# A projection's 48 weight tiles in a new order, their second parts made on VectorE instead of GpSimd

### What is the reference?

```python
h = rms_norm(x, norm1_g) * (1 + sc1) + sh1
z = h @ w_in
q, k, v, iq, ik, iw, zr, ga, gr = jnp.split(z, IN_SPLITS, axis=-1)
attn = dsa_sparse_attention(hs(q), hs(k), hs(v), iq.reshape(B, S, IDX_HEADS, IDX_DIM), ik, iw, rel_bias)
rw = rwkv7_branch(zr, tshift_mu, decay_w0, decay_up, ...)
mixed = jax.nn.sigmoid(ga) * (attn @ w_attn_br) + jax.nn.sigmoid(gr) * (rw @ w_rwkv_br)
x = x + g1 * (mixed @ w_out)
...
# in dsa_sparse_attention: the indexer picks 64 keys for each query
dots = jnp.einsum('bqhd,bsd->bqhs', qib, k_idx, preferred_element_type=F32)
idx_score = jnp.einsum('bqhs,bqh->bqs', jax.nn.relu(dots), wib.astype(F32)) * idx_scale
idx_score = jnp.where(causal[None], idx_score, -jnp.inf)
_, sel = lax.top_k(idx_score, top_k)
...
# in rwkv7_branch
z = (z + tshift_mu * (z_prev - z)).astype(F32)
decay = jnp.exp(-jnp.exp(w_log))
a = jax.nn.sigmoid(iclr_a0.astype(F32) + ad @ iclr_up.astype(F32))
kk = kk / jnp.maximum(jnp.sqrt(jnp.sum(kk * kk, axis=-1, keepdims=True)), 1e-12)
k = k * (1.0 + (a - 1.0) * k_a.astype(F32))
y = wkv7_scan(r, decay, k, v, -kk, kk * a)
```

### Which lines change?

The tiles come in the order index weights, index queries, index keys, RWKV inputs, v, q, k, gates, so the arrays that hold them and the tile numbers at which steps are put between them move. The index weights come out with heads on the partitions, and TensorE transposes them. The four v tiles are multiplied together, 512 columns at a time, behind tile 19. Each of the 48 second parts is a subtraction on VectorE, put between the steps of its chain by `win_parts`; GpSimd's subtractions for these tiles are gone. The bias is loaded ahead of the weight slot, together with the low-rank weights, and VectorE waits for it just before the attention. Some semaphores are merged.

```diff
-        win_hi3 = rounded("win_hi_three", scr_at + 4 * 10032, 3 * TILE)
-        win_hi2 = rounded("win_hi_two", scr_at + 4 * 2048, 2 * TILE)
+        v2_cols = rounded("v2_hi", scr_at + 4 * 10032, 4 * TILE)
+        v2_hi = v2_cols.rearrange("p (t c m) -> p t c m", t=4, c=KC)
+        v2_lo_cols = rounded("v2_lo", ring_at + 4 * (SLOT * PLACE[S_WIN + 6] + 2 * TILE), 4 * TILE)
+        v2_lo = v2_lo_cols.rearrange("p (t c m) -> p t c m", t=4, c=KC)
...
-        bias2, relu_i, mask2 = spare(4608, HEADS_2, T), spare(8704, 8, T), spare(11776, 384)
+        bias2, mask2 = spare(4608, HEADS_2, T), spare(11776, 384)
+        relu_i, iwT = view(2048, 8, T), view(4096, T)
...
+        BR_GROUP = 48
+        W_IW, W_IK, W_ZR, W_V, W_Q, W_GATE = 0, 5, 6, 20, 24, 32
+        U_V2 = U_Z + W_V
+        U_Q2 = U_V2 + TB
 
         def win_hi_of(i):
-
-            return (win_hi if i < 32 else win_late)[i % 4]
+            if W_V <= i < W_Q:
+                return v2_cols[:, (i - W_V) * TILE:(i - W_V + 1) * TILE]
+            return (win_hi if i < W_Q else win_late)[i % 4]
+
+        def win_lo_of(i):
+            if W_V <= i < W_Q:
+                return v2_lo_cols[:, (i - W_V) * TILE:(i - W_V + 1) * TILE]
+            place, cols = win_tile(i)
+            return slot_lo[place][:, cols]
...
-        IDX_AT, LO_AT, LORA_AT, DECAY_AT, KK_AT, KK_SQRT_AT, BONUS_AT = (18, 21, 24, 27), 30, 31, 33, 36, 37, 40
+        IW_AT, IDX_AT, LO_AT, LORA_AT, DECAY_AT, KK_AT, KK_SQRT_AT, BONUS_AT = 3, (8, 10, 12, 14), 17, 18, 19, 27, 28, 33
...
+                if n == S_WIN + 10:
+
+                    sp.wait_ge(w_used, S_WIN + 4)
+                    sp.dma_start(loraw, lora).then_inc(bias2_lora_loaded, 16)
+                    load_toeplitz(sp, bias2, HEADS_1, HEADS_2, bias2_lora_loaded)
                 sp.wait_ge(w_used, TENANT[n] + 1)
                 load(n)
-                if n == S_WIN + 10:
-
-                    load_toeplitz(sp, bias2, HEADS_1, HEADS_2, bias2_loaded)
-                    sp.dma_start(loraw, lora).then_inc(lora_loaded, 16)
...
-
-            second_part(0, slot_lo[PLACE[S_WIN]], slot(S_WIN), win_hi3)
-            second_part(1, slot_lo[PLACE[S_WIN + 1]][:, 0:2 * TILE], slot(S_WIN + 1)[:, 0:2 * TILE], win_hi2)
-            for i in range(5, 48):
-                place, cols = win_tile(i)
-                second_part(win_group(i), slot_lo[place][:, cols], slot(S_WIN + i // 3)[:, cols], win_hi_of(i))
 
...
-            u = U_Z
-            for g, (nt, w_hi, w_lo) in enumerate(((3, win_hi3, slot_lo[PLACE[S_WIN]]), (2, win_hi2, slot_lo[PLACE[S_WIN + 1]][:, 0:2 * TILE]))):
-                pe.wait_ge(win_w_lo, g + 1)
-                w_hi, w_lo = (w.rearrange("p (t c m) -> p t c m", t=nt, c=KC) for w in (w_hi, w_lo))
-                for tb in range(TB):
-                    tokens = slice(tb * P, (tb + 1) * P)
-                    proj_three(u, lambda c: (in_hi[:, c, tokens], in_lo[:, c, tokens]), lambda c: (w_hi[:, :, c, :], w_lo[:, :, c, :]),
-                               IN_PARTS if g == tb == 0 else None, nt * P)
-                    u += 1
-                if g == 0:
-                    pe.wait_ge(proj_ready, u)
-                    pe.sem_inc(w_used, 1)
...
-                if n:
-                    pe.wait_ge(relu_ready, n)
+                pe.wait_ge(relu_ready, n) if n else pe.wait_ge(iw_ready, 1)
...
-            for i in range(5, 48):
-
+            u = U_Z
+            for i in range(48):
+
+                if i == IW_AT:
+                    pe.wait_ge(proj_used, U_Z + W_IW + 1)
+                    for tb in range(TB):
+                        mm = nc.tensor.transpose(B[0][:, tb * IDX_HEADS:(tb + 1) * IDX_HEADS], iwT[0:IDX_HEADS, tb * P:(tb + 1) * P], ident[0:IDX_HEADS, 0:IDX_HEADS])
+                    mm.then_inc(iw_turned, 1)
                 if i in IDX_AT:
 
-                    pe.wait_ge(proj_used, u_of(18))
+                    pe.wait_ge(proj_used, U_Z + W_IK + 1)
                     indexer(IDX_AT.index(i))
                 if i == LORA_AT:
                     pe.wait_ge(relu_ready, 4)
-                    pe.wait_ge(lora_loaded, 16)
+                    pe.wait_ge(bias2_lora_loaded, 16 + 16 * P // SHIFTS)
                     pe.wait_ge(lora_in, 2)
                     low_rank(0, slice(0, 64), 0, 0)
...
-                pe.wait_ge(win_w_lo, win_group(i) + 1)
-                place_i, cols = win_tile(i)
-                w_hi, w_lo = win_hi_of(i), slot_lo[place_i][:, cols]
-                proj_three(u, lambda c: (w_hi[:, c * P:(c + 1) * P], w_lo[:, c * P:(c + 1) * P]), lambda c: (in_hi[:, c, :], in_lo[:, c, :]))
+                    head_sums(b2, 2).then_inc(head_sums_ready, 1)
+                if i == W_V:
+                    pe.wait_ge(win_w_lo, W_Q)
+                    for tb in range(TB):
+                        tokens = slice(tb * P, (tb + 1) * P)
+                        proj_three(u, lambda c: (in_hi[:, c, tokens], in_lo[:, c, tokens]), lambda c: (v2_hi[:, :, c, :], v2_lo[:, :, c, :]), None, ATTN_W)
+                        u += 1
+                if W_V <= i < W_Q:
+                    continue
+                pe.wait_ge(win_w_lo, i + 1)
+                w_hi, w_lo = win_hi_of(i), win_lo_of(i)
+                proj_three(u, lambda c: (w_hi[:, c * P:(c + 1) * P], w_lo[:, c * P:(c + 1) * P]), lambda c: (in_hi[:, c, :], in_lo[:, c, :]),
+                           IN_PARTS if i == 0 else None)
                 u += 1
-                if i % 3 == 0:
+                if i and i % 3 == 0:
 
                     pe.wait_ge(proj_ready, u - 1)
-                    pe.sem_inc(w_used, 1)
+                    pe.sem_inc(w_used, 2 if i == W_Q else 1)
...
-            first_part(win_hi3, S_WIN, 0, 3 * TILE)
+            for i in range(3):
+                tile_part(i)
...
-            first_part(win_hi2, S_WIN + 1, 0, 2 * TILE)
-
-            u = U_Z
-            for tb in range(TB):
-                evacuate(u, v2[:, tb, 0:3 * P], 3 * P)
-                u += 1
-            for i in range(5, 8):
-                tile_part(i)
-            for tb in range(TB):
-                act.wait_ge(proj_ready, u + 1)
-                bank = PROJ_BANKS[u % 3]
-                nc.scalar.activation(v2[:, tb, 3 * P:], bank[:, 0:P], ACT.Copy)
-                nc.scalar.activation(iw[:, tb, :], bank[:, P:P + IDX_HEADS], ACT.Copy).then_inc(proj_used, 1)
-                u += 1
-            dsts = [q2[:, c, :] for c in range(AC)] + [k2[:, c, :] for c in range(AC)] + [iqT[:, c, :] for c in range(AC)] + [ikr]
-            dsts += [zr[:, c, 1:] for c in ZR_ORDER]
+
+            dsts = [iwT] + [iqT[:, c, :] for c in range(AC)] + [ikr]
+            dsts += [zr[:, c, 1:] for c in ZR_ORDER] + [None] * 4
+            dsts += [q2[:, c, :] for c in range(AC)] + [k2[:, c, :] for c in range(AC)]
             dsts += [d[:, c, :] for d in (sig_a, sig_r) for c in range(KC)]
...
-            for i, d in enumerate(dsts, 5):
+            u = U_Z
+            for i, d in enumerate(dsts):
                 if i + 3 < 48:
-                    if i + 3 == 34:
-
-                        act.wait_ge(relu_used, 4)
                     tile_part(i + 3)
                 if i in IDX_AT:
...
-                evacuate(u, d, func=ACT.Copy if i < 32 else ACT.Sigmoid)
+                if i == W_V:
+                    for tb in range(TB):
+                        evacuate(u, v2[:, tb, :], ATTN_W)
+                        u += 1
+                if W_V <= i < W_Q:
+                    continue
+                if i == W_Q:
+
+                    act.wait_ge(relu_used, 4)
+                evacuate(u, d, func=ACT.Copy if i < W_GATE else ACT.Sigmoid)
                 u += 1
...
+
+            def win_parts(lo, hi):
+                for i in range(lo, hi):
+                    dve.wait_ge(win_w_hi, i + 1)
+                    cols = win_tile(i)[1]
+                    nc.vector.tensor_tensor(win_lo_of(i), slot(S_WIN + i // 3)[:, cols], win_hi_of(i).bitcast(F32), ALU.subtract).then_inc(win_w_lo, 1)
+
+            win_parts(0, 3)
             norm_modulated(5, scale1, 0, parts=input_parts)
             input_parts(KC - 2)
-
-            dve.wait_ge(proj_used, U_Z + 4)
-            then(nc.vector.tensor_scalar(iw, iw, IDX_HEADS ** -0.5 * IDX_DIM ** -0.5, None, ALU.mult))
+            win_parts(3, 6)
+
+            dve.wait_ge(iw_turned, 1)
+            nc.vector.tensor_scalar(iw, B[0][:, 0:TB * IDX_HEADS].rearrange("p (a h) -> p a h", a=TB), IDX_HEADS ** -0.5 * IDX_DIM ** -0.5, None, ALU.mult).then_inc(iw_ready, 1)
+            dve.wait_ge(iw_ready, 1)
             causal = cst("causal")
             parts = {1: slice(0, T), 0: slice(T, T + P)}
-            dve.wait_ge(bias2_loaded, 16 * P // SHIFTS)
             then(nc.vector.memset(zr[:, :, 0:1], 0.0))
...
+            win_parts(6, 8)
+
+            def shift_differences(lo, hi):
+
+                dve.wait_ge(proj_used, U_Z + W_ZR + (ZR_ORDER.index(hi - 1) + 1))
...
+
+            def shift_mixed(lo, hi):
```

(127 more changed lines are left out.)

### Where does the old version spend its time?

How to read it: one execution, slowest core, us unless ns; L and a number is a source line. 1 busy time by engine, 2 the same in 40 slices (tenths; PEclk the granted TensorE clock), 3 DMA queues, 4 the chain that set the end, 5 groups by cost and what they waited for, 6 DMA issues and landing times.

```text
span 1585.5 us, 25975 instructions
## 1 busy us (share of the span) xinstructions
PE 1444.8 (91%) x11088; PEld 1131.5 (71%) x11088; DVE 654.6 (41%) x1039; ACT 507.1 (32%) x869; POOL 163.0 (10%) x73
## 2 busy tenths in 40 slices
PE   5799998999989999599777887889999999999996
PEld 3799997955889999499675776765555455454553
DVE  5655646443165555504988436431111111111113
ACT  2333325435143333344533223312112222222222
POOL 0000000000000000286650005500000000000000
PEclk7999999999899999799886899979999999999999
DMA  9645452279825454005305024319889999999990
GB/s 365 265 176 199 159 198 80 54 312 425 336 80 186 173 191 170 36 1 168 112 1 239 3 82 160 144 47 426 334 332 371 411 415 405 412 415 404 410 407 30
DMA packets 36167, 362.17 MB, mean 228 GB/s; under 512 B 3955, under 2 KB 5107, under 8 KB 7412
## 3 DMA queue, kind: packets, MB, share of 16 engines
q1 hardware_dynamic: 35364, 358.50, 56.9%
q0 software_dynamic: 720, 2.46, 0.7%
HBM read 358.25 MB, written 2.69 MB: 228 GB/s over the span
## 4 chain that ended last, share of the span: by engine, by line
PE 81%; DVE 15%; ACT 2%; issue 1%; DMA 1%; SPq 0%; DVEq 0%; PEld 0%; ACTq 0%
PE banks L1005 14%; PE banks L562 11%; PE banks L564 11%; PE banks L563 11%; PE banks L1034 7%; PE banks L961 4%; PE banks L969 4%; PE banks L541 2%; DVE scr L1616 2%; PE banks L644 2%; PE banks L688 2%; PE banks L827 1%; PE banks L601 1%; PE banks L618 1%; PE banks L852 1%
## 5 line engine op out<-in xcount | busy, mean ns | idle before, releaser
L1005 PE MATMUL banks<-ring,scr 128*64 128x512 f32 x1024 | 225.4, 593 | 0.7 <-ACT scr L1338 0.7
L562 PE MATMUL banks<-h_hi,gu_hi 128*128 128x256 f32 x704 | 201.0, 285 | 13.3 <-DVE h_lo L1423 13.3
L563 PE MATMUL banks<-h_lo,gu_hi 128*128 128x256 f32 x704 | 200.6, 285 | 0.0
L564 PE MATMUL banks<-h_hi,slot_lo 128*128 128x256 f32 x704 | 200.5, 285 | 0.0
L1005 PEld LDWEIGHTS banks<-ring,scr 128*64 128x64 f32 x1024 | 73.1, 137 | 145.5 <-issue 144.6
L562 PEld LDWEIGHTS banks<-h_hi,gu_hi 128*128 128x128 f32 x704 | 136.5, 194 | 14.2 <-issue 14.2
L563 PEld LDWEIGHTS banks<-h_lo,gu_hi 128*128 128x128 f32 x704 | 136.6, 194 | 0.0
L564 PEld LDWEIGHTS banks<-h_hi,slot_lo 128*128 128x128 f32 x704 | 136.5, 194 | 0.0
L1851 DVE TENSOR_TENSOR out_lo<-banks,out_hi 128x512 fp32r<-128x512 f32 x64 | 44.3, 692 | 202.2 <-ACT out_hi L1367 202.2
L1034 PE MATMUL banks<-ring,scr 128*64 128x512 f32 x512 | 116.9, 598 | 0.9 <-ACT scr L1361 0.9
L564 PE MATMUL banks<-slot_lo,slot_lo 128*128 128x256 f32 x408 | 116.5, 286 | 0.0
(11 more groups left out here) (383 smaller groups left out, 3164.8 us busy)
## 6 DMA issues: line engine op xcount, KB each, us to landing
ring<-ws SPq DMA_DIRECT2D x93, 1536.0 KB, 7.3
ring<-experts SPq DMA_DIRECT2D x64, 2048.0 KB, 10.0
ring<-experts SPq DMA_DIRECT2D x64, 1024.0 KB, 9.8
ring<-experts SPq DMA_DIRECT2D x1, 3072.0 KB, 11.5
scr<-bias_line POOLq DMA_DIRECT2D x4, 512.0 KB, 8.5
bias_line<-scr SPq DMA_DIRECT2D x1, 1536.0 KB
x<-xT SPq DMA_DIRECT2D x1, 1024.0 KB, 5.0
scr<-pool_w SPq DMA_DIRECT2D x1, 1024.0 KB, 8.2
```

What stands on the lines that cost most here:

```text
L562: nc.tensor.matmul(out, hi, move_hi, start=start, stop=False, skip_group_check=True)
L563: nc.tensor.matmul(out, hi, move_lo, start=False, stop=False, skip_group_check=True)
L564: return nc.tensor.matmul(out, lo, move_hi, start=False, stop=stop, skip_group_check=True)
L1005: mm = nc.tensor.matmul(B[4][CAP * j:CAP * (j + 1), :], hs[:, c, CAP * u:CAP * (u + 1)], unit(u)[:, c * 512:(c + 1) * 512], start=(c == 0) ...
```

### What were the times without the change?

| | us |
|---|---|
| median of 3 runs (lowest, highest) | 1594.67 (1589.64, 1595.92) |
| the profiled execution, its span | 1585.5 |
| TensorE matmul busy | 1444.8 (91%) |
| VectorE busy | 654.6 (41%) |
| ScalarE busy | 507.1 (32%) |
| GpSimd busy | 163.0 (10%) |
| first matmul of the projection | 664.5 |
| start of VectorE's index scores | 732.9 |
| start of the sparse attention | 848.9 |

### What was predicted before the run?

VectorE, not TensorE, was taken to set the stage's end; its 47 us head start goes to 25 us net of subtractions and some 20 us of waits, leaving 5 to 7 us gained in all: 1588 us, range 1573 to 1604.

### Faster or slower?

Slower: a run takes 0.61% more time than it did.

The changed kernel takes 1601.07 us in the median of 11 runs (1599.04 to 1611.21), the kernel before 1594.35 us (1586.40 to 1600.16). The ratio is 1.0061, 95% interval 1.0039 to 1.0083: slower by 0.6%.

What follows compares the result with a forecast made beforehand.

Steps and rivals of the forecast that it cites:

- A gain of 5 to 7 us: Whole stage: attention starts near 844 us instead of 848.9 and TensorE enters it without its idle stretch, 5 to 7 us gained.
- The collision of the normalisation: Final normalisation on VectorE: it no longer collides with a GpSimd subtraction, about 7 us, all on the path.
- The chain of index scores starting near 686 us: VectorE's indexer chain: needs six tiles instead of eighteen, so it starts near 686 us instead of 733.
- VectorE's added work: VectorE: 48 subtractions of about 1.2 us, some 58 us, against about 33 us of collisions lost, 25 us net.
- the head start: VectorE's indexer chain: starts 47 us earlier, spent on 25 us net of subtractions and some 20 us of new waits.
- Some 20 us of new waits on VectorE: VectorE: some 20 us from TensorE's three-tile limit, four indexer rounds over three engines, and the value product before tile 24.
- The sum itself: VectorE's chain: 47 us head start less 25 and some 20; then about 75 us from near 765, attention near 844.
- The part of tile 24 ready to be made near 765 us: After the value product of about 10 us: tile 24 can be prepared, and the last 24 tiles start near 765 us.
- From tile 24 to the attention: Last 24 tiles at 2.8 us of TensorE each, with two head sums: about 75 us, both engines nearly level.
- The attention entered by TensorE without an idle stretch: Start of the sparse attention: TensorE enters it without its earlier idle stretch, part of the 5 to 7 us gained.
- its own rival: Tiles 8 to 24: starved TensorE at half clock, 5.7 us a tile, attention near 860, 1605 us; slower given 0.24.
- Two rivals: Follow-up rivals on VectorE: some 58 us of added subtractions are the cost, or the 15.4 us value-product wait is.

### Why was the prediction wrong?

The stage below is the stretch from the reciprocal that opens the final normalisation to VectorE's first step of the sparse attention. A gain of 5 to 7 us was forecast, and the kernel became 0.6% slower. The main cause of the measured outcome: in each of the four index rounds the change puts the second part of an odd tile behind VectorE's eight index steps. TensorE's next tile then waits for those steps, the next round's ReLU waits for that tile, and the next steps wait for the ReLU. With just these four subtractions moved ahead of the round's wait, the kernel took 1591.76 us, as much as before (ratio 0.9994, 0.9970 to 1.0018), where the changed kernel took 1601.07 us, and the stage shrank from 222.2 to 205.3 us (208.4 before).

- **The collision of the normalisation, said to be worth about 7 us: right, at 6.1 us.** The eight steps went from 9.65 to 3.26 us, and from its first reciprocal to the next the normalisation went from 16.6 to 10.5 us. With GpSimd making the parts in the new order it was 15.7 us again. The Trainium skill, "SBUF — State Buffer", section "Who interferes with whom", says that VectorE and GpSimd share one pair of ports under an exclusive lock; the trace agrees, since one of the eight steps before lasted 6.88 us, as long as GpSimd's subtraction beside it, which started at 644.97 us and took 6.88 us. VectorE's step in its timeline before the change:

```profile
645.25 6.88 DVE L1569 SCALAR_TENSOR_TENSOR x<-x,vecs,rinv 128x256 f32<-128x256 f32 x1
```

- **The chain of index scores starting near 686 us: right.** It started at 687.4 us.
- **VectorE's added work, put at 25 us net (58 us of subtractions less 33 us of collisions): too high.** Over the whole stage VectorE was busy 124.7 us before and 139.1 after, 14.4 us more. From the chain's first index step to the attention's first step it was 104.2 and 116.1 us (the length of the chain less the idle times in its timeline), 11.9 us more: the normalisation and nine of the subtractions stand ahead of the chain, so the 25 us hold in part what the head start already holds.
- **Some 20 us of new waits on VectorE: this is the step that failed.** Between the same two steps VectorE idled 13.5 us before and 60.8 us after, 47.3 us more. Waits and work together took 59.2 us, and the head start was 45.5 us; the difference is the 13.7 us by which the stage's end came later. Of the 60.8 us, 19.8 fell in the ring, ahead of the three later rounds (4.1 before); the prediction named the round trip from TensorE over ScalarE to VectorE, but not that TensorE's next tile waits for the part behind the steps, so that the trip closes to a ring. Another 23.8 us stood around the value tiles, and 11.2 us at the end, where VectorE was done and TensorE was not. Even with the four parts moved VectorE idled 44.9 us, 31.4 more than before: there too it waited 11.2 us at the end for TensorE, so the rest of its head start did not come out.
- **The sum itself does not close.** A head start of 47 us less 25 and less 20 leaves 2 us, where the attention was put 4.9 us earlier (844 against 848.9), and 75 us from 765 us lead to 840, not to 844.
- **The part of tile 24 ready to be made near 765 us: it came at 781.0.** Of the 39.2 us from the first round to the fourth, 17.4 go when the parts stand ahead of the wait (21.8 us); with matmuls of zeros put into TensorE's gaps, 6.1 go (33.0 us). From the fourth round to tile 24 filling took another 6.1 us (54.5 to 48.4), moving the parts none (54.8). So both matter: the ring makes the waits, and the waits cost the clock.
- **From tile 24 to the attention, about 75 us with both engines level (79 by its two times, 765 and 844): nearly right.** It was 82 us, at the full clock. From tile 24's part to VectorE's first step of the attention it took 83.3 us, and as long with the four parts moved and with the gaps filled.
- **The attention entered by TensorE without an idle stretch, a gain of about 2 us: entered so, but the gain did not last.** TensorE's wait of 5.44 us ahead of the attention's first matmul is gone. From VectorE's first step of the attention to the large reciprocal behind it went 115.2 us before and 112.6 after, but to the end of the execution it was 734.9 us both times.

The prediction named its own rival: TensorE starved between tiles 8 and 24, its clock at half, attention near 860 us, 1605 us. That is in the main what happened, though the clock was at half only in a part of that stretch: tile 11 took 5.5 us at a granted clock of 0.50, the attention's first matmul came at 863.2 us, and the time was 1601.07 us. It was held for the less likely case, and the sum that gave the forecast has no term for the clock: its tiles take 2.8 us each, TensorE's full pace. The Trainium skill, "TensorE: Matmul & The Clock Gate", section "HAM oscillation — how this bites in real kernels", describes a loop whose waits between bursts put the clock down so that each burst starts at half rate. The trace agrees: after each of two waits of 3.31 us the tile ran in a stretch granted 0.66 and 0.50, and with matmuls of zeros in the gaps the stretches from 690 to 740 and from 740 to 782 us, granted 0.76 and 0.80 in the changed kernel, were granted 1.00.

Two rivals were tested. The subtractions as such do not explain the loss: with all 48 on VectorE and four of them moved, the stage is 3.1 us shorter than before. They are not free either: with all 48 made by GpSimd in the new order the stage took 201.8 us, 3.5 us less than with the four moved, and the kernel 1578.33 us, 13.4 us less. The stage accounts for only 3.5 of the 13.4; the profiled executions of the two entered it 6.8 us apart, in code that neither edit touches, and whether that stands behind the medians too is not shown. And VectorE's 15.4 us of waiting for the value product is not the bottleneck: filling 5 us of it with useful steps left the time where it was (1599.95 us, ratio to before 1.0067, against 1.0061 for the changed kernel).

What stays open is how the loss divides between the wait and the clock: with the gaps filled the stage of the profiled execution was 13.3 us shorter, the median of ten runs 6 us. Open too is what TensorE's wait of 8.8 us for the last value part costs, since it is there in the changed kernel and with the four parts moved.

### What carries over to other kernels?

When an engine's chain is given extra work that another engine waits for, put each piece ahead of the chain's own next wait if its input is already there, not behind the steps that follow the wait; here that put four pieces of 1.2 us ahead of steps of 3 to 4 us and of the wait for them, and was worth 0.7% of the whole kernel. Follow the ring once around before counting waits: if the next round's input needs the piece, every delay is paid once per round. Ask also which engine ends the stage once the first one is relieved: waits saved on VectorE count no longer where TensorE's tiles end it. And where TensorE gets new waits in a loop, work out the time at half of the clock too; here the tiles behind two waits of 3.31 us ran at 0.66 and 0.50.

### What did the runs show of the hardware?

Operations with two inputs on VectorE and on GpSimd slow each other. Before the change three of eight index steps took 2.38 us instead of 0.36 beside GpSimd's subtractions of 2.4 us. Later in the stage both engines are slowed. With GpSimd making the parts in the new order, its rows from 811 to 824 us and VectorE's row among them read:

```profile
811.60 9.57 POOL L508 TENSOR_TENSOR slot_lo<-ring,win_late 128x1024 fp32r<-128x1024 f32 x3 [0.48 <-ACT win_late L1208]
821.12 3.39 POOL L508 TENSOR_TENSOR slot_lo<-ring,slot_lo 128x1024 fp32r<-128x1024 f32 x1
...
818.82 3.43 DVE L1702 TENSOR_TENSOR ring<-ring 128x1024 f32<-128x1024 f32 x1
```

GpSimd's subtraction took 3.2 to 3.4 us instead of 2.4, and VectorE's product beside it 3.43 us instead of 1.22, as if the two took turns (2.4 and 1.22 make 3.6). A reciprocal of the same size on VectorE, one input only, took 6.55 us with GpSimd busy beside it and 6.55 us in the changed kernel without.

In the attention the clock is at its lower level although TensorE is busy. Before the change it was busy 26.4 of the first 29.4 us of the attention and was granted 0.50 throughout:

```profile
850.62:880.00 29.38, 26.38 (x78) 16.60 (x79) 19.20 (x64) 12.02 (x43) 0.00 (x0) 0.50 0.49 209
```

After the change it entered the attention at the full clock, and between 870 and 890 us it was at 0.50 again, busy 18.9 of these 20 us:

```profile
870.00:890.00 20.00, 18.91 (x56) 11.43 (x54) 13.30 (x47) 8.69 (x32) 0.00 (x0) 0.50 0.74 316
```
